# VectorE adds four squared rows ahead of TensorE's sums by token; the program's head takes one norm row and four weight units first

**Profiler page.** How to read it: one execution, slowest core, us unless ns; L and a number is a source line. 1 busy time by engine, 2 the same in 40 slices (tenths; PEclk the granted TensorE clock), 3 DMA queues, 4 the chain that set the end, 5 groups by cost and what they waited for, 6 DMA issues and landing times.

```text
span 2573.1 us, 40153 instructions
## 1 busy us (share of the span) xinstructions
PE 2433.1 (95%) x17336; PEld 1920.8 (75%) x17336; DVE 1031.8 (40%) x1812; ACT 804.9 (31%) x1487; POOL 283.6 (11%) x307
## 2 busy tenths in 40 slices
PE   7899989999999999898899999989899999999998
PEld 6777668987466468786677878877678888888886
DVE  6224542121143225304534544664733434344444
ACT  4124442222232213315534534442522122221212
POOL 1200002120101110000000010220311000000003
PEclk9999999999999999999989999999999999999999
DMA  4110111123001332300011130002411111111103
GB/s 159 33 49 29 54 50 66 55 69 116 22 1 64 133 115 82 81 24 1 1 36 66 33 116 13 17 24 96 134 58 50 49 50 49 50 49 45 54 25 131
DMA packets 112960, 151.10 MB, mean 59 GB/s; under 512 B 13808, under 2 KB 74352, under 8 KB 112656
## 3 DMA queue, kind: packets, MB, share of 16 engines
q1 hardware_dynamic: 105488, 121.79, 14.9%
q0 software_dynamic: 7296, 26.74, 2.7%
HBM read 121.25 MB, written 27.26 MB: 58 GB/s over the span
## 4 chain that ended last, share of the span: by engine, by line
PE 86%; DVE 5%; ACT 3%; issue 2%; DMA 2%; POOL 1%; SPq 0%; DVEq 0%; ACTq 0%; POOLq 0%
PE PS L101 81%; PE PS L104 5%; DVE R L71 1%; DVE Wr L63 1%; ACT Wr L97 1%; DVE W L63 1%; DMA RAWS<-w_in 1%; ACT W L97 1%; DVE Ar L63 0%; ACT PS L98 0%; DMA C<-c_invf 0%; ACT C L97 0%; DVE R L63 0%; DVE A L63 0%; POOL R L63 0%
## 5 line engine op out<-in xcount | busy, mean ns | idle before, releaser
L101 PE MATMUL PS<-Wr,Ar 128*128 128x512 f32 (+2 forms) x2976 | 700.6, 392 | 8.2 <-DVE Wr L63 4.4
L101 PEld LDWEIGHTS PS<-Wr,Ar 128*128 128x128 f32 x2976 | 551.3, 192 | 125.6 <-ACT C L97 9.5
L101 PE MATMUL PS<-Ar,Wr 128*128 128x512 f32 (+1 forms) x2592 | 609.6, 396 | 3.6 <-DVE Ar L63 3.6
L101 PEld LDWEIGHTS PS<-Ar,Wr 128*128 128x128 f32 (+1 forms) x2592 | 493.7, 191 | 109.9 <-DVE Ar L63 3.8
L101 PE MATMUL PS<-Wr,Rr 128*128 128x512 f32 x1536 | 350.6, 389 | 0.0
L63 DVE TENSOR_TENSOR Wr<-RAWS,Wr 128x1024 fp32r<-128x1024 f32 (+2 forms) x148 | 176.9, 1204 | 407.6 <-ACT Wr L97 406.2
L101 PEld LDWEIGHTS PS<-Wr,Rr 128*128 128x128 f32 x1536 | 288.3, 188 | 59.9
L97 ACT ACTIVATE Wr<-RAWS 128x1024 fp32r<-128x1024 f32 (+2 forms) x148 | 152.1, 1038 | 413.8 <-PE PS L101 347.4
L63 DVE TENSOR_TENSOR R<-PS,R 128x512 f32<-128x512 f32 x240 | 160.9, 689 | 135.5 <-PE PS L101 135.5
L97 ACT ACTIVATE R<-PS 128x512 f32<-128x512 f32 (+3 forms) x128 | 69.9, 556 | 392.2 <-PE PS L101 221.0
L101 PE MATMUL PS<-W,R 128*64 128x128 f32 (+2 forms) x1088 | 168.0, 342 | 7.2 <-DVE W L82 5.1
(11 more groups left out here) (133 smaller groups left out, 2013.3 us busy)
## 6 DMA issues: line engine op xcount, KB each, us to landing
RAWS<-w_in SPq DMA_DIRECT2D x36, 512.0 KB, 4.5
RAWS<-w_ffn_up SPq DMA_DIRECT2D x32, 512.0 KB, 4.1
RAWS<-w_ffn_down SPq DMA_DIRECT2D x32, 512.0 KB, 3.5
RAWS<-w_in_first SPq DMA_DIRECT2D x25, 512.0 KB, 4.0
weights_kept<-C POOLq DMA_DIRECT2D x32, 256.0 KB, 2.3
RAWS<-w_out SPq DMA_DIRECT2D x16, 512.0 KB, 5.4
C<-weights_kept SPq DMA_DIRECT2D x32, 256.0 KB, 2.6
x_kept<-R POOLq DMA_DIRECT2D x16, 512.0 KB, 2.9
```

The lines of the kernel that those rows point to most:

```text
L101: return self.e.matmul(out, l, r, start=start, stop=stop) if self.e else self.none
```

**Starting point.**

| | before |
|---|---|
| median of 3 runs | 2575.45 us (2575.31 to 2576.91) |
| profiled execution, its own time | 2574.85 us |
| span of its trace | 2573.1 us |
| TensorE matmuls busy | 2433.1 us (95%) |
| VectorE busy | 1031.8 us (40%) |
| ScalarE busy | 804.9 us (31%) |
| mean granted TensorE clock | 0.973 |
| chain that ended last | TensorE 86%, VectorE 5%, ScalarE 3%, issue 2%, DMA 2% |

**Task.**

```python
def first_block(x, ...):
    h = rms_norm(x, norm_in[layer])          # x * rsqrt(mean(x*x)) * gain
    proj = h @ w_in[layer]                   # q is its first 512 columns
    cos_d, sin_d = rope_tables(positions, DIFF_HEAD_DIM)
    dq = apply_rope(dq, cos_d, sin_d)
...
def second_block(x, ...):
    z = h @ w_in_first
    zs = _token_shift(z[..., 3 * D_ATTN:], mu_shift[i])
    attn = _rms_norm(_dilated_attention(q, k, v), attn_out_gain[i])   # mean over 512 columns
    rw = _rwkv7(r_r, k_r, v_r, xw, xa, xg, ...)
    mixed = jnp.concatenate([attn, rw], axis=-1) @ w_out[i]
```

**Patch.** In the second block VectorE adds the four squared rows to one (three adds of 128x1024), and TensorE sums only that row: 8 matmuls instead of 32. At the head the gain of the first norm is loaded as one row and spread over the partitions by two matmuls with a row of ones and a copy out of PSUM, where a broadcast load brought it before; the raw ring has a fourth buffer, and the loads go in the order x tile 0, unit 0 and 1, x tile 1, unit 2 and 3, x tile 2 and on. ScalarE and VectorE take the units between the steps of the first two tiles. The first matmuls of a token tile wait only for the first half of its split parts, the third unit's for the second half.

```diff
...
     def start(self):
         self.made = self.used = self.slot_i = self.raw_i = 0
-        self.slots, self.raw_n, self.may_grow = 6, 3, True
-        self.slot_user, self.raw_user, self.held = [None] * 6, [None] * 3, [False] * 6
+        self.slots, self.raw_n, self.may_grow = 6, 4, True
+        self.slot_user, self.raw_user, self.held = [None] * 6, [None] * 4, [False] * 6
         self.at, self.upto, self.loaded, self.extra, self.extra_raw, self.extra_place = {}, {}, 0, {}, {}, []
     def pump(self, anchor, force=False, times=1):
...
         load = Loads([signal(f"load{i}", 16) for i in range(6)])
         store = Loads([signal(f"store{i}", 16) for i in range(8)])
-        w_raw = [signal(f"w_raw{i}", 16) for i in range(3)]
+        w_raw = [signal(f"w_raw{i}", 16) for i in range(4)]
         w_hi, w_lo, w_used = signal("w_hi"), signal("w_lo"), signal("w_used")
...
                 columns[name], columns["at"] = at, at + n
             return st[:, columns[name]:columns[name] + n]
-        W = Weights([RAWS[:, 1024 * j:1024 * j + 1024] for j in range(3)], WR, [RR[:, 4096 + 2048 * j:6144 + 2048 * j] for j in range(2)],
+        W = Weights([RAWS[:, 1024 * j:1024 * j + 1024] for j in range(3)] + [R[:, 11264:12288]], WR, [RR[:, 4096 + 2048 * j:6144 + 2048 * j] for j in range(2)],
                     w_raw, w_hi, w_lo)
         w_in = a["w_in"][0]
         for c0 in (0, 512, 1024):
-            W.slab(w_in, c0)
+            W.slab(w_in, c0, raws=3 if c0 else 4)
         for c0 in (3264, 4288, 2752):
             W.slab(w_in, c0, slots=4)
         W.slab(w_in, 1536)
...
-        def pe_tokens_steps(pe, key, n, t, us, waits, last, emptied):
+        def pe_tokens_steps(pe, key, n, t, us, waits, last, emptied, later=()):
             b = bank[key] = allb.next()
             wait_all(pe, free[b] + waits)
             tok = slice(128 * t, 128 * t + 128)
             for j, (u, wh, wl) in enumerate(us):
-                pe.wait_ge(*w_lo[u])
+                wait_all(pe, [w_lo[u]] + (list(later) if j == 2 else []))
                 for k in range(2):
                     e = j == 3 and k == 1
                     hi, lo = wh[:, k, 0:n], wl[:, k, 0:n]
...
                     free[b] = [emptied]
                 yield
-        def pe_tokens(pe, key, n, t, us, waits, last, emptied):
-            for _ in pe_tokens_steps(pe, key, n, t, us, waits, last, emptied):
+        def pe_tokens(pe, key, n, t, us, waits, last, emptied, later=()):
+            for _ in pe_tokens_steps(pe, key, n, t, us, waits, last, emptied, later):
                 pass
             W.pump(key, times=4 if last else 1)
...
         V3 = R2.rearrange("p (t d) -> p t d", t=8)
         xr = R[:, 0:8192].rearrange("p (t d) -> p t d", t=8)
         n_in_row = R[:, 10240:11264]
+        ones_row = R[0:1, 15104:15232]
         x_scaled = [R[:, 8192:9216], R[:, 9216:10240]]
         lrow = R[:, 14336:14592]
         od3 = R0.rearrange("p (h t d) -> p h t d", h=4, t=8)
...
             def turn_rope(key, bufs, t):
                 pe_turn(pe, key, bufs[t % 2], 4, [rot_sum[key]], allb, lambda j0: tr_act[(*key, j0)])
+            wait_all(pe, [load["norm_in"], table["ones"]])
+            for k in range(2):
+                m = pe.mm(Bk[4 + k], ones_row, n_in_row[0:1, 512 * k:512 * k + 512], True, True)
+            m.then_inc(*mm_done("norm_in"))
+            free[4] = free[5] = [table["norm_in"]]
             parts(("h", 0), x_scaled[0], 8, [scaled["h", 0]])
-            for j in range(3):
+            for j in range(4):
                 W.pump(("start", j))
             us = W.take4(pe, "q")
             for t in range(8):
                 if t < 7:
                     parts(("h", t + 1), x_scaled[(t + 1) % 2], 8, [scaled["h", t + 1]])
-                pe_tokens(pe, ("q", t), 512, t, us, [t_lo["h", t, 4]], t == 7, rot_sin["q", t])
+                pe_tokens(pe, ("q", t), 512, t, us, [t_lo["h", t, 0]], t == 7, rot_sin["q", t], [t_lo["h", t, 4]])
                 if t:
                     turn_rope(("q", t - 1), rot_qk[0], t - 1)
             turn_rope(("q", 7), rot_qk[0], 7)
...
             def mix_rows():
                 b = bank["mix", "ss"] = allb.next()
-                wait_all(pe, free[b] + [ms_sum["mixa", p] for p in range(4)] + [load["hsel"]])
+                wait_all(pe, free[b] + [ms_mean["mixa", "squares"], load["hsel"]])
                 for t in range(8):
-                    for p in range(4):
-                        m = pe.mm(Bk[b][:, 2 * t:2 * t + 2], mix_sq[p][:, 128 * t:128 * t + 128], hsel, p == 0, p == 3)
+                    m = pe.mm(Bk[b][:, 2 * t:2 * t + 2], mix_sq[0][:, 128 * t:128 * t + 128], hsel, True, True)
                 m.then_inc(*mm_done("mix", "ss"))
                 free[b] = [ms_mean["mixa", "sum"]]
                 yield
...
         def scalar(act):
             last_sum[0] = None
-            for t in range(2):
-                act_mean_sq(act, ("h", t), xr[:, t, :], [load["x", t]])
+            act_mean_sq(act, ("h", 0), xr[:, 0, :], [load["x", 0]])
+            W.hi(act, ("start", 0))
             act_parts(act, ("h", 0), 8, 0)
-            for j in range(3):
+            W.hi(act, ("start", 1))
+            act_mean_sq(act, ("h", 1), xr[:, 1, :], [load["x", 1]])
+            for j in (2, 3):
                 W.hi(act, ("start", j))
             act.wait_ge(*table["end"])
             act.act(cosT, R[:, 14848:15104], ACT.Sin).then_inc(*rope_sin("cos"))
...
         def vector(dve):
             def scale_h(t):
                 ss = dve_mean_sq(dve, ("h", t))
-                wait_all(dve, [load["norm_in"]] + ([tr_done["h", t - 2, 4]] if t > 1 else []))
+                wait_all(dve, [table["norm_in"]] + ([tr_done["h", t - 2, 4]] if t > 1 else []))
                 dve.stt(x_scaled[t % 2], xr[:, t, :], ss, n_in_row, ALU.mult, ALU.mult).then_inc(*scaled("h", t))
-            for t in range(2):
-                scale_h(t)
+            dve.memset(ones_row, 1.0).then_inc(*table("ones"))
+            dve.wait_ge(*mm_done["norm_in"])
+            dve.copy(n_in_row, PS[:, 2048:3072]).then_inc(*table("norm_in"))
+            scale_h(0)
+            W.lo(dve, ("start", 0))
             dve_parts(dve, ("h", 0), 8, 0)
-            for j in range(3):
+            W.lo(dve, ("start", 1))
+            scale_h(1)
+            for j in (2, 3):
                 W.lo(dve, ("start", j))
...
             dve.ts(mu_less[0:96, 13:14], mu_c[0:96, 13:14], -1.0, ALU.mult, 1.0, ALU.add)
             dve.ts(ka_less, ka_c, -1.0, ALU.mult, 1.0, ALU.add).then_inc(*zero_dve("less"))
             dve.wait_ge(*zero_dve["less"])
+            for p in (0, 2):
+                wait_all(dve, [ms_sum["mixa", p], ms_sum["mixa", p + 1]])
+                dve.tt(mix_sq[p], mix_sq[p], mix_sq[p + 1], ALU.add).then_inc(*ms_mean("mixa", "pair", p))
+            wait_all(dve, [ms_mean["mixa", "pair", 2]])
+            dve.tt(mix_sq[0], mix_sq[0], mix_sq[2], ALU.add).then_inc(*ms_mean("mixa", "squares"))
             count = [0]
             def stream(key, cols, less, dst, waits=()):
...
             row = lambda name, i=0: bass_rows(a[name], 128)
             get(("x", 0), xr[:, 0, :], xsrc[:, 0, :])
             get("ident", ident, a["c_ident"])
-            get("norm_in", n_in_row, row("norm_in"))
-            W.load_until(sp, ("start", 0))
+            get("norm_in", n_in_row[0:1, :], a["norm_in"])
+            W.load_until(sp, ("start", 1))
             get(("x", 1), xr[:, 1, :], xsrc[:, 1, :])
-            W.load_until(sp, ("start", 2))
+            W.load_until(sp, ("start", 3))
             for t in range(2, 4):
                 get(("x", t), xr[:, t, :], xsrc[:, t, :])
             get("posi", posi.bitcast(I32), a["positions"].rearrange("b (t p) -> p (b t)", p=128))
             get("invf", invf, a["c_invf"])
-            W.load_until(sp, "q")
             for t in range(4, 8):
                 get(("x", t), xr[:, t, :], xsrc[:, t, :])
             W.load_until(sp, ("q", 1))
```

**Effect.** About level: a run takes 0.46% less time than it did.

| | before | after |
|---|---|---|
| median of the runs timed together (6 each) | 2577.8 us (2575.31 to 2581.36) | 2565.72 us (2563.08 to 2571.1) |
| ratio, 95% interval | | 0.9954 (0.9941 to 0.9967) |
| span of the trace | 2573.1 us | 2564.5 us |
| TensorE matmuls busy | 2433.1 us | 2427.6 us |
| VectorE busy | 1031.8 us | 1035.9 us |

What follows compares the result with a forecast made beforehand. TensorE was taken to bound the kernel at the second block's sums: 10.2 us from fewer sums, up to 2.3 us from the clock, less 0.5 us for a dip, gave 2575.45 - 12 = 2563.5 us, range 2559 to 2568.5.

Steps and rivals of the forecast that it cites:

- That TensorE bounds the stage and the sums lie on the path: Second block: TensorE goes straight from the sums by token to the stream's next matmuls, with no idle time between.
- That eight sums take 1.0 us, so 10.2 us go: Second block: 32 sums take 11.2 us; the eight left take about 1.0 us at the high clock, saving 10.2 us.
- That the clock holds and returns up to 2.3 us: Wide matmuls behind the second block's sums: the clock holds through the short stretch, returning up to 2.3 us more.
- The 0.5 us set against it for a dip: Second block: 0.5 us set against the gain for a dip of the clock that may stay.
- That VectorE's three adds cost nothing: Second block: adds of 1.23 us each; the added row is there near 1326, some 9 us before TensorE asks.
- That the head brings about nothing: Head: the wait for unit 3 goes, but tile 1's projection waits elsewhere; reordering moves that chain 2 us either way.
- tile 1's projection still hangs on the sines and the norm of tile 2 behind them: Head: tile 1's projection, at 30.81, hangs on tile 2's norm, which waits for the sines.
- The way to the other side, low clock just behind the sums all the same and a head 7 us later: Clock falls for 13 us behind the sums; head slips 7 us, tile 1's turning waiting behind two weight units; about 2576 us.

**Why the prediction was right, and where a term was off.**

**The main cause.** The kernel became 12.1 us faster because TensorE no longer runs a long row of narrow sums, which cost it both their own time and half of its clock. With the sums' part of the change alone the kernel was 0.9948 of the time before (0.9926 to 0.9970), and the stretch from the sums to the end of the next 24 wide matmuls took 7.28 us, exactly as in the full change, where it was 19.10 us. With the head's part alone the ratio was 1.0006 (0.9988 to 1.0024). The forecast time was 2563.5 us, and 2565.72 us were measured; the 2.2 us between them are the kernel before, whose median is 2577.8 us over six runs and was 2575.45 us over the first three.

**That TensorE bounds the stage and the sums lie on the path: right.** In the trace of before TensorE goes from the sums to the next wide matmuls with no idle time, and all 11.82 us taken out of the stretch stay out: the next 72 wide matmuls take 16.52 us to the following group both before (1355.12 to 1371.64) and after (1342.97 to 1359.49).

**That eight sums take 1.0 us, so 10.2 us go: the term was mis-sized.** The forecast took a row of the timeline that counts six (0.72 us) for six sums. Such a row counts records, and an f32 matmul of this kind leaves two of them, so the six are three sums. The 8 sums that are left stand as x16 and take 1.70 us; the 32 of before are x64. The sums' time fell from 11.18 to 1.70 us, 9.48 us and not 10.2. Counting the instructions of the program (8 blocks of 4) against the records of the timeline shows this ahead of time.

**That the clock holds and returns up to 2.3 us: right, and in full.** The 24 wide matmuls fell from 7.92 to 5.58 us, 2.34 us. The 0.5 us set against it for a dip was not needed: the granted clock is 1.00 over the sums and over the wide matmuls. So 9.48 + 2.34 = 11.82 us, where 12 were forecast. The gain on the sums was put 0.7 us too high, and 0.5 us were taken off for a dip that did not come; that these two nearly cancel is luck. Eight sums in a row do not hold the clock everywhere, though: 58 us further on in the same trace, eight such sums right behind eight matmuls of 32 rows took 2.25 us, and the 5.2 us of wide matmuls behind them ran at a granted clock of 0.50. The first two such rows behind 32-row matmuls took 1.95 to 2.58 us in each of the five traces, where a row behind 24 wide matmuls took 1.84 us. So the forecast was right for this place, where 72 wide matmuls stand ahead of the sums; why the clock falls at the others was not tested.

**How much of it is the clock.** The prediction took the two parts together, and the runs part them. At the high clock the records cost 0.106 us each (1.70 us for 16), so by estimate the 64 of before would have taken 6.8 us; 4.4 us of their 11.18 and the 2.34 us behind them are then the low clock, 6.7 us of 11.82. With all 32 sums kept, but four of them behind each three wide matmuls, the clock stayed at 1.00, the stretch was 6.36 us shorter than before, and the time fell to 0.9978 (0.9967 to 0.9988). In the trace of the kernel with the new head alone, which has its 32 sums in one row, the clock fell later and the stretch was 1.64 us shorter than before, so spreading was worth 4.72 us against that one. By the traces, then, about half of the gain is the clock, and that half varies between executions; the times alone put it at 3.1 to 8.5 us.

In the kernel before, TensorE was busy for 8.50 of 8.50 us from 1337.90 to 1346.40, at a granted clock of 0.50. The Trainium skill, "TensorE: Matmul & The Clock Gate", section "Why this matters for your kernels", asks for no long idle gaps of TensorE between bursts to hold the clock. By an idle gap alone the clock would not have fallen here. The measurement decides: in this kernel an unbroken row of narrow matmuls lowered the clock with TensorE busy throughout.

**That VectorE's three adds cost nothing: right.** They take 1.23 us each and end at 1325.77, forecast near 1326; TensorE's first sum starts at 1334.90.

**That the head brings about nothing: right in the sum.** The forecast was that tile 1's projection still hangs on the sines and the norm of tile 2 behind them. That chain kept its pace: the sines start at 24.23 us where they started at 23.72, and the projection at 30.70 where it was 30.81. The 3.74 us wait for the fourth weight unit inside tile 0's projection is gone, but TensorE waits for tile 2's norm instead (2.79 us idle ahead of its turning). Two things in the head went the other way and were not in the sum. The matmuls that spread the norm row took 3.77 us, and VectorE's copy behind them ends at 9.14 us, so the row is ready no sooner than the broadcast load had it, at 8.99 us. And tile 0's projection starts at 19.38 us, not 17.34, since tile 1's turning stands ahead of it in TensorE's list; the forecast named that as its danger, and it happened, but it cost nothing while tile 1's projection waits for the sines. Tile 1's projection took 6.45 us, where it took 5.75 before, with a granted clock of 0.50 from 29 to 31 us; that is no cost of the new head, as in the two other kernels with the old head it took 6.59 and 6.40 us, at the same 0.50.

**The way to the other side, low clock just behind the sums all the same and a head 7 us later: neither came.** Over the wide matmuls behind the eight sums the granted clock is 1.00 in the full change and with the sums alone, and in the full change tile 1's projection starts 0.1 us earlier than before.

**What to carry to other kernels.**

A row of matmuls with very few columns costs TensorE more than its own time: look at the granted clock over it and over the wide matmuls behind it before pricing its removal, and count how many records one matmul leaves. Where an engine with slack can add the operands first, both costs go; where it cannot, spreading the narrow matmuls among wide ones kept the clock here and brought about half as much in the traces (6.36 us of 11.82). A short row is no safe row: eight sums behind wide matmuls ran at the high clock, eight behind matmuls of 32 rows did not. A load or a wait that is taken out of a head brings nothing as long as another chain, here the sines and the next tile's norm, ends at the same time.

**What the runs showed of the hardware that was not expected.**

An f32 matmul with 2 columns leaves two records of 0.106 us each at the high clock, so one sum costs about 0.21 us although it streams two columns. Spreading one row over 128 partitions by two f32 matmuls of 1x512 took 3.77 us ahead of the 1.22 us copy, and was no faster than the broadcast load of 512 KB that it replaced (ready at 9.14 us against 8.99). The granted clock fell to 0.50 with TensorE busy for 8.50 of 8.50 us, in a row of 32 such sums, and stayed at 1.00 over the same 32 sums when three matmuls of 128x512 stood between each four. The point at which the clock falls in the same row of sums differed between two executions: in one the records were slow from 1337.88, 2.7 us behind the first sum, in the other still fast 3.5 us behind it.
